# Moving the copy of the old values behind the sixth tile of down-projection weights

### What does this kernel compute?

```python
z = h @ w_in                      # rq, rk, rv, rg, aq, ak, av
k_all = jnp.concatenate([k_buf, ak], axis=1)
v_all = jnp.concatenate([v_buf, av], axis=1)
...                               # retention, attention over k_all, v_all
k_new, v_new = k_all[:, T:], v_all[:, T:]      # T = 8 new rows, 2048 in all
x = x + rmsnorm(mix @ w_out, g_post_mix)
gu = rmsnorm(x, g_pre_ffn) @ w_gu
f = (silu(gate) * up) @ w_down
x = x + rmsnorm(f, g_post_ffn)
```

### Which lines change?

The eight requests that copy the old values go out of the loop that streams `w_in` (they stood behind the second piece of the value weights), and into the loop that loads `w_down`: they are made after the request for tile 5 and before the one for tile 6. `len(wd)` is 6. The copy of the old keys keeps its place. Nothing else is changed.

```diff
-            COPY_AFTER = (unit_of(RQ, 0), unit_of(AV, 1))
...
-            tab_on_its_way = False
             for n in range(RING_W, UNITS):
                 load_piece(n)
-                if n in COPY_AFTER:
+                if n == unit_of(RQ, 0):
                     for _ in range(8):
                         copy_window()
-                    if not tab_on_its_way:
-                        sp.wait_ge(row_ready, 3)
-                        sp.dma_start(tab, row[:, :]).then_inc(tab_stored, 16)
-                        tab_on_its_way = True
+                    sp.wait_ge(row_ready, 3)
+                    sp.dma_start(tab, row[:, :]).then_inc(tab_stored, 16)
...
             for n in range(2, KT):
+                if n == len(wd):
+                    for _ in range(8):
+                        copy_window()
                 load_down(n)
```

### Where does the old version spend its time?

How to read it: one execution, slowest core, us unless ns; L and a number is a source line. 1 busy time by engine, 2 the same in 40 slices (tenths; PEclk the granted TensorE clock), 3 DMA queues, 4 the chain that set the end, 5 groups by cost and what they waited for, 6 DMA issues and landing times.

```text
span 401.7 us, 6689 instructions; the slowest of 8 cores (398.7 to 401.7 us)
## 1 busy us (share of the span) xinstructions
PE 389.3 (97%) x2864; PEld 345.7 (86%) x2864; DVE 147.3 (37%) x314; ACT 93.2 (23%) x183; POOL 69.4 (17%) x61
## 2 busy tenths in 40 slices
PE   8999999999999999999989999989999999999992
PEld 8678876777789999989767769989999999999992
DVE  1778789512133544543423322045212221200004
ACT  3766213000000613002155222435000000021110
POOL 1078546300002000303516100000000000000002
PEclk9999999999999999989999999999999999999998
DMA  6965209994049689864895628999999999925001
GB/s 173 308 228 165 104 1 271 158 166 142 0 170 290 258 171 156 165 190 110 217 219 140 212 112 235 326 332 332 336 345 339 344 344 335 345 82 212 2 2 55
DMA packets 21552, 81.27 MB, mean 202 GB/s; under 512 B 5102, under 2 KB 8942, under 8 KB 17193
## 3 DMA queue, kind: packets, MB, share of 16 engines
q1 hardware_dynamic: 21378, 80.70, 68.5%
q10 hardware_dynamic: 144, 0.14, 0.1%
HBM read 79.14 MB, written 10.02 MB: 222 GB/s over the span
## 4 chain that ended last, share of the span: by engine, by line
PE 88%; DMA 4%; DVE 3%; ACT 3%; SPq 0%; issue 0%
PE psum L1410 38%; PE psum L1684 19%; PE psum L1696 10%; PE psum L1626 4%; PE psum L1355 2%; DMA w_raw<-w_in 2%; PE psum L1383 2%; DMA x_in<-x_win 2%; PE psum L1559 2%; PE psum L1513 1%; PE psum L1526 1%; PE psum L1479 1%; PE psum L1428 1%; PE psum L1540 1%; PE psum L1339 1%; ACT w_hi L841 1%
## 5 line engine op out<-in xcount | busy, mean ns | idle before, releaser
L1684 PE MATMUL psum<-h,gu 128*128 128x136 f32 x704 | 82.2, 279 | 1.1 <-ACT h L964 1.1
L1684 PEld LDWEIGHTS psum<-h,gu 128*128 128x128 f32 x704 | 81.8, 190 | 1.4 <-issue 1.3
L1410 PE MATMUL psum<-w_hi,h_hi 128*128 128x512 f32 x160 | 66.2, 414 | 0.0
L1410 PE MATMUL psum<-w_hi,h_lo 128*128 128x512 f32 x160 | 63.2, 395 | 0.0
L1410 PE MATMUL psum<-w_lo,h_hi 128*128 128x512 f32 x160 | 63.0, 394 | 0.0
L1696 PE MATMUL psum<-f_t,wd 128*128 128x136 f32 x352 | 40.9, 279 | 0.0
L1696 PEld LDWEIGHTS psum<-f_t,wd 128*128 128x128 f32 x352 | 40.8, 190 | 0.0
L841 ACT ACTIVATE w_hi<-w_raw,g_pre_mix_t 128x512 fp32r<-128x512 f32 x32 | 21.0, 714 | 81.7 <-DMA w_raw<-w_in 81.7
L1410 PEld LDWEIGHTS psum<-w_hi,h_hi 128*128 128x128 f32 x160 | 30.1, 188 | 7.3 <-issue 0.9
L1410 PEld LDWEIGHTS psum<-w_hi,h_lo 128*128 128x128 f32 x160 | 30.0, 188 | 7.0
L1410 PEld LDWEIGHTS psum<-w_lo,h_hi 128*128 128x128 f32 x160 | 30.2, 189 | 5.5
(11 more groups left out here) (211 smaller groups left out, 489.2 us busy)
## 6 DMA issues: line engine op xcount, KB each, us to landing
gu<-w_gu SPq DMA_DIRECT2D x22, 1024.0 KB, 18.0
wd<-w_down SPq DMA_DIRECT2D x8, 1408.0 KB, 22.8
w_raw<-w_in SPq DMA_DIRECT2D x15, 512.0 KB, 5.7
w_two<-w_in SPq DMA_DIRECT2D x6, 1024.0 KB, 9.8
wo<-w_out SPq DMA_DIRECT2D x8, 512.0 KB, 10.0
ks_sample<-cache_k SPq DMA_DIRECT2D x8, 510.0 KB, 20.8
vs_sample<-cache_v SPq DMA_DIRECT2D x8, 510.0 KB, 17.3
x_in<-x_win SPq DMA_DIRECT2D x7, 512.0 KB, 5.7
```

Of the source, the lines that this page charges most:

```text
L1410: mm = pe.matmul(out, x, w, start=(k, m) == (0, 0), stop=(k, m) == (KT - 1, len(terms) - 1))
L1684: mm = pe.matmul(gate_up_bank(i, n)[:, 0:NT], gu[n % len(gu)][:, i, k, :], h2[:, k, :], start=(k == 0), stop=(k == KT - 1))
```

### How long did it take before?

| | |
|---|---|
| time of the profiled execution | 403.52 us |
| its span on the slowest core | 401.7 us |
| spans of the eight cores | 398.7 to 401.7 us |
| TensorE busy | 389.3 us, 97% of the span |
| VectorE, ScalarE, GpSimd busy | 147.3, 93.2, 69.4 us |
| TensorE's share of the chain that ended last | 88% |
| rate of transfers, 262 to 353 us (gate and up) | 334 GB/s, transfer engines 98% busy |
| rate of transfers, 353 to 394 us (down projection) | 72 GB/s, transfer engines 20% busy |
| rate of transfers, 145 to 165 us (the copy is under way) | 187 GB/s, transfer engines fully busy |

### What happened to the run time?

The edit hardly moved the run time (+0.46%).

The changed kernel took 405.68 us (median of 11 runs) beside 404.5 us for the kernel before in 11 runs on the same chip. The ratio is 1.0046, with a 95% interval of 1.0031 to 1.006: slower by 0.46%, some 1.9 us (1.3 to 2.4). The two medians alone stand 1.2 us apart. The measured time is inside the predicted range, and nothing gained, a little lost is the measured outcome. But the loss is larger than forecast. The predicted 403.9 us is 0.5 us above the 403.41 us of the first three runs of the kernel before, and the measured loss is some 1.9 us; of the 1.8 us between 403.9 and 405.68, 1.1 us is that the kernel before itself took 404.5 us in the longer series.

What follows compares the result with a forecast made beforehand. TensorE's matmuls were taken to set the time where the copy leaves and arrives. With 0 gained in the mixing stage and 0 to 1 us of new wait at tile 6, the forecast was 403.9 us, range 402.7 to 408.0.

Steps and rivals of the forecast that it cites:

- Nothing gained in the mixing stage: Mixing stage: taking out the 8 copy requests removes nothing from the path, since nobody waited for the cache keys; 0 gained.
- The copy starts at about 353 us and runs about 27 us, as at its old place: Down projection: the copy starts when the sixth weight tile lands, takes 26 to 27 us as before, ends near 379.5.
- Served in order: SyncE's queue: requests seem served in order, as keys asked for behind the copy landed 8 us after its last part.
- the forecast 4.3: Down projection: tile 6, 1408 KB, needs about 4.3 us more after the copy ends, at the rate of the loads.
- The wait at tile 6, 0 to 1 us: Down projection: tile 6 lands near 384, wanted at 383.6, so 0 to 1 us of new wait.
- a change within 0.3%: Whole kernel: time stays within 0.3% of the kernel before; chance 0.52.
- The other side, 3 to 5 us because the cores' copies share memory worse or transfers come late: Down projection: tiles 6 and 7 come 3 to 5 us late, about 407.5 us; slower by over 0.3% had chance 0.40.

### Why was the prediction right?

**The cause.** The kernel became slower by 0.46% because tile 6 of the down-projection weights lands behind the copy, 26.7 us after its request instead of about 6, where 25.5 us (five tiles of 5.1) are free; TensorE waits 1.1 to 1.9 us on the four cores that come last to this stage, and in the profiled execution one of them set the time (it waited 1.3 us, and its down projection took 1.6 us longer in all). With the copy at this place and a second one back in the mixing stage, the ratio was 1.0056 (1.0035 to 1.0078) with the wait at tile 6; with the copy requested behind tile 7, it was 1.0018 (1.0001 to 1.0036) and no core waited; with no copy of the values, 1.0007 (0.9985 to 1.0029) and no wait.

**Nothing gained in the mixing stage: right.** The prediction counted 0 there, because nobody waited for what the copy held up. Leaving the copy out altogether gave a ratio of 1.0007: 4.18 MB less moved, and no time won. In the changed kernel the cache keys, requested behind the copy before, landed at 153.1 us instead of 179.7, and nothing became faster by it.

**The copy starts at about 353 us and runs about 27 us, as at its old place: the length held, the end was 2.5 us too early.** It was put to end near 379.5. Its last request was made at about 331.3 us and landed 50.7 us later, at 382.0. From the first part landed to the last the copy took 22.0 us here (360.0 to 382.0) and 22.5 at the old place (149.5 to 172.0), so it was not slower; its beginning was. The forecast took the transfer engines to be free for the copy alone at 353 us, when tile 5 would have landed as before; tile 5 landed at about 361, and the first part of the copy beside it. The price of one request of 510 KB ahead of tile 6 is 3.2 us: with twelve instead of eight ahead, the landing of tile 6 went from 26.7 to 39.5 us and the wait to 14.1 us; with four ahead tile 6 landed after 13.0 us and nobody waited.

**Served in order: right in its effect, not in every step.** Tile 6 landed 3.4 us behind the last part of the copy (385.4 against 382.0), near the forecast 4.3. But the queue is not served one request after the other. The first part of the copy landed at 326.8 + 33.2 = 360.0 us, ahead of tile 5, which was requested before it, at 326.0, and landed at about 360.9, 34.9 us from its request instead of 27.4. The Trainium skill, page "DMA: Bandwidth & Descriptors", section "Queues, rings and completion order", says that completion is not first in, first out for one issuing engine; the trace agrees, with 360.0 against 360.9 us.

**The wait at tile 6, 0 to 1 us: the mis-sized term.** The forecast landing was near 384.0 against a need at 383.6. On the slowest core it was 385.4 against 384.1, so the wait is 1.3 us, up to 1.9 on another core. The copy ended 2.5 us later than forecast and tile 6 followed it sooner, by 0.9 us, so the tile landed 1.4 us later than the forecast 384.0; the need was 0.5 us later too, and the wait grew from 0.4 to 1.3 us. The 0.5 us added to the 403.41 us of the kernel before was therefore too little, against a measured loss of some 1.9 us. That the measured time lies well inside 402.7 to 408.0 owes something to the width of the range, and the outcome with the largest chance, a change within 0.3%, did not come. With a slack of 25.5 us filled to within a microsecond, such a miss decides whether a core waits at all: with tile 6 landing after 23.3 to 24.8 us, four cores had no wait.

**The other side, 3 to 5 us because the cores' copies share memory worse or transfers come late: not reached, but there is a trace of it.** On core 7 the transfer engines fell from 338 to 231 GB/s at 348 us, fully busy, before any of its own copy moved. What moved there were packets of weights, 11 KB each; core 6 moved packets of its copy, 32 KB each, in the same time (first core 7 from 346 to 348 and from 348 to 350 us, then core 6 from 348 to 350; the sizes are the MB shared among the packets of 512 B and more):

```profile
DMA packets 63, 0.68 MB, mean 338 GB/s; under 512 B 3, under 2 KB 3, under 8 KB 3
DMA packets 51, 0.46 MB, mean 231 GB/s; under 512 B 10, under 2 KB 10, under 8 KB 10
...
DMA packets 34, 0.57 MB, mean 283 GB/s; under 512 B 16, under 2 KB 16, under 8 KB 16
```

So the copies of cores that are ahead seem to slow the last weights of those behind, tile 5 here; no run took the other cores' copies away, so this is a reading of the trace and not shown. With the copy requested by ScalarE, in its own queue, the slowest core waited 3.4 us and lost 1.7 us more to the clock, ratio 1.0158 (1.0133 to 1.0182).

**What is open.** The three kernels without a wait at a tile had ratios of 1.0018, 1.0012 and 1.0007, all a little above 1, with intervals that reach 1.0001 or below. A remainder of up to 0.2% away from the down projection is neither shown nor ruled out; putting the copy back in the mixing stage did not recover it (1.0056 against 1.0046). Tile 6 took 26.5 to 27.3 us on the four late cores and 23.3 to 24.8 on the others; the slowed weights above would make the late ones later, but this was not isolated.

### What carries over to other kernels?

A transfer that nobody waits for still has a price at the place where it stands, and the price is read from whoever is requested behind it: compare request to landing with the time from request to use (here 26.7 against 25.5 us, 6 before). If such work has to stand near the end, put it behind the last request that the end needs, provided that its own end still fits, or split it: half of it ahead of tile 6 left 12.5 us of slack. Here no place was faster than the old one in the middle of the kernel, where nobody waited for what stood behind. Another queue was no way around it, since the two queues used the same transfer engines; and an idle stretch of the transfer engines is no free room when the tile that ends it is requested in the middle of it.

### What did the runs show of the hardware that was not expected?

- A wait can cost more than its length. Behind a wait of 14.1 us the granted clock was 0.50 to 0.51 for about 6 us of work, and the next 88 matmuls took 13.33 us instead of 10.47; behind one of 3.4 us 12.14. But behind waits of 1.3 us, and on another core 3.2 us, they took 10.47, with the clock at 1.00. The price did not follow the length of the wait: behind the longest, 15.1 us, they took 11.89.
- The same transfer engines, fully busy, carried 334 to 340 GB/s of weights and 164 to 188 GB/s of the copy, with all eight cores copying: by the time of the transfer engines a byte copied from memory to memory was about twice as dear here.
- A weight tile requested in SyncE's queue while ScalarE's queue held the copy had moved no byte some 5 us later, and landed after 28.8 us; in the same queue behind the same copy it took 26.7 us. The copy in ScalarE's queue had begun later in the stage, so the two landings are not a clean comparison of the queues.
